# Dense expert phases of a one-layer step: group 0 of `u` by kind of half ahead of the last scores, low halves earlier, second values ahead of second gates, first value halves inside the last groups

**Profiler page.** One profiled execution on the slowest core, in us unless ns is written; L12 is line 12 of the kernel. 1 busy time (PEld: TensorE's weight loads), 2 busy tenths in 40 slices (PEclk: granted clock), 3 DMA queues, 4 the chain that ended last, 5 costly groups with the idle time before them and its releaser, 6 DMA issues.

```text
span 2184.0 us, 35760 instructions
## 1 busy us (share of the span) xinstructions
PE 2068.2 (95%) x14513; PEld 1810.4 (83%) x14513; DVE 1531.0 (70%) x2655; ACT 757.8 (35%) x940; POOL 611.5 (28%) x515
## 2 busy tenths in 40 slices
PE   7999977778989989999999999999999999999997
PEld 7998866666547779899898899988899999999997
DVE  6526564666237898788998898896767666776676
ACT  5334443343021013344444544454321222122213
POOL 8144537350000000222332242222433223322330
PEclk9999988889999999999999999999999999999999
DMA  5122210020141214677787797779988888888873
GB/s 188 59 55 57 60 37 2 8 81 12 50 149 39 78 48 170 220 256 274 293 321 263 270 358 269 256 257 378 378 312 291 302 310 310 295 300 310 316 261 120
DMA packets 175771, 437.45 MB, mean 200 GB/s; under 512 B 12192, under 2 KB 92832, under 8 KB 165280
## 3 DMA queue, kind: packets, MB, share of 16 engines
q1 hardware_dynamic: 127552, 242.81, 32.1%
q0 software_dynamic: 36864, 134.23, 16.5%
q10 hardware_dynamic: 11232, 58.73, 6.6%
HBM read 368.57 MB, written 67.17 MB: 200 GB/s over the span
## 4 chain that ended last, share of the span: by engine, by line
PE 67%; DVE 14%; ACT 2%; issue 2%; POOL 2%; DMA 0%; ACTq 0%; DVEq 0%; POOLq 0%
PE bank L1904 29%; PE bank L1834 23%; PE bank L1843 3%; PE bank L1739 3%; DVE sc L2444 1%; DVE si L2443 1%; DVE si L2446 1%; DVE isel L2586 1%; DVE sv L2442 1%; DVE sv L2445 1%; DVE u_lo L2451 1%; PE bank L1784 1%; DVE rw_d L2266 1%; DVE sca L2457 1%; PE bank L1376 1%
## 5 line engine op out<-in xcount | busy, mean ns | idle before, releaser
L1834 PE MATMUL bank<-xhi,u_hi 128*128 128x448 f32 x1024 | 386.7, 378 | 9.3 <-DVE u_lo L2451 8.7
L1904 PE MATMUL bank<-w_hi,v_hi 128*128 128x448 f32 x1024 | 378.5, 370 | 5.5 <-DVE w_lo L2689 5.5
L1904 PE MATMUL bank<-w_hi,v_lo 128*128 128x448 f32 x1024 | 378.1, 369 | 0.0
L1904 PE MATMUL bank<-w_lo,v_hi 128*128 128x448 f32 x1024 | 378.1, 369 | 0.0
L761 POOL DMA_INDIRECT sca<-in_pu_rows,pick x128 | 173.6, 1356 | 729.0 <-DVE sdot L2457 444.0
L1834 PE MATMUL bank<-xhi,u_lo 128*128 128x448 f32 x1024 | 376.3, 367 | 0.0
L1834 PE MATMUL bank<-xlo,u_hi 128*128 128x448 f32 x1024 | 375.3, 367 | 0.0
L761 POOL DMA_INDIRECT rows_v<-in_pv,pick x128 | 197.3, 1542 | 440.4 <-DVE xs L2671 393.9
L2695 DVE TENSOR_TENSOR v_lo<-v_raw,v_hi 128x4096 fp32r<-128x4096 f32 x32 | 141.6, 4425 | 184.6 <-ACT v_hi L1199 184.6
L1199 ACT ACTIVATE v_hi<-v_raw 128x4096 fp32r<-128x4096 f32 x32 | 116.1, 3627 | 440.4 <-PE bank L1904 423.3
L1904 PEld LDWEIGHTS bank<-w_hi,v_hi 128*128 128x128 f32 x1024 | 192.9, 188 | 25.2 <-issue 5.8
(11 more groups left out here) (632 smaller groups left out, 3502.9 us busy)
## 6 DMA issues: line engine op xcount, KB each, us to landing
u_raw<-in_pu SPq DMA_DIRECT2D x64, 1024.0 KB, 5.1
v_raw<-in_pv SPq DMA_DIRECT2D x32, 2048.0 KB, 16.8
act_scratch<-actb ACTq DMA_DIRECT2D x64, 448.0 KB, 5.9
gate_scratch<-gst ACTq DMA_DIRECT2D x14, 2048.0 KB, 9.2
wts<-act_scratch SPq DMA_DIRECT2D x32, 896.0 KB, 4.7
gring<-gate_scratch SPq DMA_DIRECT2D x32, 896.0 KB, 8.5
wring<-in_w_q SPq DMA_DIRECT2D x4, 2048.0 KB, 8.7
wp_raw<-in_w_in SPq DMA_DIRECT2D x7, 1024.0 KB, 5.5
```

Of the source, the lines that this page charges most:

```text
L1834: ins = mm(bank[b][:, 0:DS], lhsT, rhs[:, 0:DS], **on)
L1904: ins = mm(bank[c][:, 0:DS], lhsT, rhs[q][:, e, :], **on)
```

**Timings so far.**

- three runs: 2169.95 us median, 2168.93 to 2180.32
- the profiled execution: 2185.72 us, of which the span of instructions 2184.0
- mean granted clock of TensorE: 0.97
- TensorE busy: 2068.2 us, 95% of the span
- VectorE busy: 1531.0 us, 70%
- ScalarE, GpSimd busy: 757.8 us, 611.5 us
- DMA: 437.45 MB, mean 200 GB/s

**Task.**

```
def block(xb):                                   # rows of x, after the norm
    q = (xb @ w_q).reshape(PEER_BLOCK, PEER_HEADS, 2, PEER_QDIM // 2)
    s = jnp.einsum('bhpd,hpkd->bhpk', q, sub_keys)
    sv, si = lax.top_k(s, PEER_TOPK)             # 16 of 128 keys, for 8 heads x 2 halves
    cand = sv[:, :, 0, :, None] + sv[:, :, 1, None, :]
    cv, ci = lax.top_k(cand.reshape(...), PEER_TOPK)
    idx = i1 * N_KEYS + i2                       # 16 of 16384 experts per head
    gate = jax.nn.softmax(cv, axis=-1)
    act = gelu(einsum('bhkd,bd->bhk', u_emb[idx], xb))
    return einsum('bhk,bhkd->bd', gate * act, v_emb[idx])
```

**Change tried.** It has five parts.

1. TensorE computes group 0 by kind of product: all 16 matmuls of `u_hi` by `xhi`, then the 16 with `xlo`, then the 16 with `u_lo`, each with a wait of its own. It does so between `scores(14)` and `scores(15)`, which now stands behind it; group 1 follows, and the loop starts at group 2.
2. ScalarE makes `u_hi` of groups 0 and 1 right after it evicts query tile 14. VectorE makes `xlo` and `u_lo` of group 0 inside the key lists of `j` 13 (ahead of `t` 3), `u_lo` of group 1 behind them, that of 2 ahead of the last list of `j` 14, that of 3 two lists into `j` 15, and that of 4 ahead of the best pairs of row tile 4.
3. Six instead of eight dots of gathered rows stand ahead of group 12; turns 13 and 29 have five instead of four.
4. SP sends the second values ahead of the second gates.
5. In the last groups ScalarE makes the first `v_hi` ahead of the evictions of group 62, and the first `w_hi` behind its store; VectorE makes the first `v_lo` and the first weights ahead of the last two dots. In the sums VectorE makes the second `v_lo` and `w_lo` ahead of the first added rows instead of in the middle of four.

```diff
-HEAD_DOTS, TAIL_DOTS = 8, [3, 2]
-DOTS = [4 if j % 16 > 11 else 2 for j in range(32)] + ...
+HEAD_DOTS, TAIL_DOTS = 6, [3, 2]
+DOTS = [5 if j in (13, 29) else 4 if j % 16 > 11 else 2 for j in range(32)] + ...
@@ SP
             load_acts(1, act_d[1])
-            sp.wait_ge(S("row_used"), SLOTS)
-            load_gates(1, gate_v[1])
             for q in range(2):
                 sp.wait_ge(S(f"u_lo_ready{q}"), UG // 2)
             load_values(1, pv_g[1])
+            sp.wait_ge(S("row_used"), SLOTS)
+            load_gates(1, gate_v[1])
@@ ScalarE
             for j in range(16):
...
+                if j == 14:
+                    split_u(0)
+                    split_u(1)
...
-            split_u(0)
             for g in range(HEAD0):
-                split_u(g + 1)
+                if g:
+                    split_u(g + 1)
...
             for g in range(GATED_END, UG):
                 if g + 1 < UG:
                     split_u(g + 1)
+                if g + 2 == UG:
+                    high_values(0, 0)
                 gelu_tile(g, 0)
-                if g + 1 == UG:
-                    high_weights(0, 0)
                 gelu_tile(g, 1)
                 store_acts(g)
                 if g + 2 == UG:
-                    high_values(0, 0)
+                    high_weights(0, 0)
@@ TensorE
                 scores(j - 1)
-            scores(15)
...
-            pe.sem_inc(S("dots_done"), 2 * GU)
-            pe.wait_ge(S("xlo_ready"), 1)
-            with pe.Fori(0, HEAD0 // 2) as i:
+            pe.wait_ge(S("xhi_ready"), 1)
+            pe.wait_ge(S("u_hi_ready"), 1)
+            for m, (u, x) in enumerate(((u_hi, xhi), (u_hi, xlo), (u_lo, xhi))):
+                if m == 1:
+                    pe.wait_ge(S("xlo_ready"), 1)
+                if m == 2:
+                    pe.wait_ge(S("u_lo_ready0"), 1)
+                for e in range(GU):
+                    if m == 0:
+                        pe.wait_ge(S("qT_ready"), 15 + e)
+                    for kt in range(KD):
+                        ins = mm(bank[2 * e][:, 0:DS], u[:, 0, kt, 128 * e:128 * e + 128], x[:, kt, 0:DS],
+                                 start=m == 0 and kt == 0, stop=m == 2 and kt == KD - 1)
+                    if m == 2:
+                        ins.then_inc(S("dots_done"), 1)
+            scores(15)
+            for e in range(GU):
+                dots(0, 2, 1, e)
+            with pe.Fori(0, HEAD0 // 2 - 1) as i:
                 for q in range(2):
                     for e in range(GU):
-                        dots(i, 2, q, e)
+                        dots(i, 2, 2 + q, e)
@@ VectorE
-            for j in range(14):
+            for j in range(16):
                 dve.wait_ge(S("scores_done"), j + 1)
                 for t in range(5):
+                    if (j, t) == (13, 3):
+                        dve.wait_ge(S("qproj_done"), 16)
+                        dve.wait_ge(S("xhi_ready"), 1)
+                        TT(xlo[:, :, 0:DS], ...).then_inc(S("xlo_ready"), 1)
+                        split_u(0)
+                    if (j, t) in ((14, 4), (15, 2)):
+                        split_u(j - 12)
                     key_list(j, t)
-                dve.sem_inc(S("scores_read"), 1)
+                if j < 14:
+                    dve.sem_inc(S("scores_read"), 1)
+                if j == 13:
+                    split_u(1)
...
-            split_u(3)
             candidates(4)
-            for h in range(5):
-                best_pairs(4, h)
             split_u(4)
-            for h in range(5, 8):
+            for h in range(8):
                 best_pairs(4, h)
             shift_gates(0, 4)
             positions(4)
...
             for j in range(2):
                 split_u(GATED_END + j + 1)
+                if j == 1:
+                    dve.wait_ge(s_gst[0], 16 * (NCH // 2 + 1))
+                    split_v(0)
+                    weights(0)
                 for r in range(sum(TAIL_DOTS[:j]), sum(TAIL_DOTS[:j + 1])):
                     sample_dot(DOT0[-1] + r)
-            dve.wait_ge(s_gst[0], 16 * (NCH // 2 + 1))
-            split_v(0)
-            weights(0)
             split_weights(0)
...
-                    if r == 2 and g + 1 < EG:
+                    if r == (2 if g else 0) and g + 1 < EG:
                         split_v(g + 1)
                         split_weights(g + 1)
                     sample_add(4 * g + r)
```

More of the change, by code:

```diff
@@ L45 @@
 assert QUAD0[-1] == DS // 4
-HEAD_DOTS, TAIL_DOTS = 8, [3, 2]
-DOTS = [4 if j % 16 > 11 else 2 for j in range(32)] + [1 if q == 4 else 2 for q in QUADS[32:45]] + [3] * 4
+HEAD_DOTS, TAIL_DOTS = 6, [3, 2]
+DOTS = [5 if j in (13, 29) else 4 if j % 16 > 11 else 2 for j in range(32)] + [1 if q == 4 else 2 for q in QUADS[32:45]] + [3] * 4
 DOT0 = [HEAD_DOTS + sum(DOTS[:j]) for j in range(len(DOTS) + 1)]
@@ L1119, in _, with split_u @@
                 columns_out(t)
+            def split_u(g):
+                act.wait_ge(s_u[g % 2], 16 * (g // 2 + 1))
+                act.wait_ge(S("dots_done"), GU * (g + 1))
+                act.activation(u_hi[:, g % 2, :, :], u_raw[:, g % 2, :, :], ACT.Copy).then_inc(S("u_hi_ready"), 1)
             for j in range(16):
@@ L1132, in _ @@
                 act.sem_inc(s_gst[q], 16)
-            def split_u(g):
-                act.wait_ge(s_u[g % 2], 16 * (g // 2 + 1))
-                act.wait_ge(S("dots_done"), GU * (g + 1))
-                act.activation(u_hi[:, g % 2, :, :], u_raw[:, g % 2, :, :], ACT.Copy).then_inc(S("u_hi_ready"), 1)
             def gelu_tile(g, e):
@@ L1806, in scores @@
                 ins.then_inc(S("scores_done"), 1)
+            pe.sem_inc(S("dots_done"), 2 * GU)
             scores(0)
```

12 lines of the change are left out of this document (1 added, 11 removed).

**Predicted.** VectorE's queue was taken to pace the head and its chain to `w_lo` to end the tail. Gains of 9.0 − 1.0 + 6.7 = 14.7 us off the median 2169.95 gave 2155.3; forecast 2155.5, 8-in-10 range 2149 to 2165.

**Effect.** The kernel now needs 0.52% less time.

The changed kernel takes 2159.81 us (median of 22 runs, 2153.28 to 2172.70) beside 2173.11 for the kernel before (22 runs, 2167.90 to 2184.75): 13.3 us less by the medians. The recorded ratio of the runs, which is not that of the medians (0.9939), is 0.9948 (95% interval 0.9931 to 0.9965), so 7.6 to 15.0 us less. The forecast was 2155.5, a gain of 14.7.

What follows compares the result with a forecast made beforehand.

Steps and rivals of the forecast that it cites:

- Head: Dense phase up to group 12: of 16.9 us lost, 9.0 us gained, 8 to 10 by the bounds.
- The wait at group 5: Head: TensorE newly waits 5.8 us for `u_lo` of group 5, with 2.1 us of slow clock behind it.
- group 8: Head: `u_lo` of group 8 is done at 880.2 and needed at 880.6, so no wait.
- No wait at group 12: Head: two dots fewer bring `u_lo` to about 916, TensorE comes at 920; the 4.05 us wait and its slow clock go.
- Fifth dots: Turns 13 and 29 of the one-hots: each fifth dot costs TensorE 0.5 us, 1.0 us lost in all.
- landing time: Fifth dots' gathered rows: with landing time L TensorE waits L − 5.9; landings 4.2 to 14.1 us, median 6.6.
- Rival 1: Turns 13 and 29: rows landing in 10 us cost 11 us instead of 1; 2165 us, chance 0.13.
- Rival 4: Turns 13 and 29: landings of 14.1 us cost 29 us, slower than before; 2183 us, chance 0.04.
- Tail: Last dots to first sums: TensorE waits 0.9 us instead of 5.5, at full clock; 6.7 us gained.
- Rival 2: Sums: second gates come late, 4 us of wait and 2 of slow clock; 2161 us, chance 0.11.
- Loads of weights: Group 0 on TensorE: order by kind loses no shared load; the skill's rule would lose 16 loads, 3 us.
- The level: Whole kernel: 14.7 us off the profiled execution gives 2171.0, off the median of the runs 2155.3.

Runs made afterwards that it cites:

- experiment 7: The changed kernel run again, unchanged: 2158.06 us, ratio to the kernel before 0.9918.
- Experiment 9: The changed kernel with only `u_lo` of group 5 moved, to behind four best pairs: 2154.90 us in one execution.
- experiment 1: The kernel before with the head's reorder alone, sample dots and tail as before: ratio to the kernel before 0.9968.
- experiment 3: The changed kernel with the sample dots as before, eight in the head and four in turns 13 and 29: ratio to the kernel before 0.9946.
- experiment 10: The changed kernel with the second values' low halves behind two sample adds in group 0 of the sums: 2162.05 us in one execution.
- experiment 6: The changed kernel with SyncE's old order, second gates ahead of second values: 2169.02 us, ratio to the kernel before 0.9973.
- experiment 4: The changed kernel with `u_lo` of group 5 after four best pairs and later ones one step earlier: 2148.39 us, ratio to the kernel before 0.9881.

**Why the prediction was right.**

*Head, 9.0 forecast, 8.6 to 9.9 measured.* The steps held one by one. `xlo` ended at 791.3 and the second kind started at 791.82, so the margin forecast (0.8) was 0.5. `u_lo` of group 5 came 2.1 us earlier than before, 2.3 by the forecast. The wait at group 5 is 6.2 us instead of 5.8, its half clock 2.0 (2.3 in experiment 7) instead of 2.1; group 8, with 0.4 us to spare by the forecast, is not waited for. Experiment 9 shows why the sum held: what VectorE has to do before a group sets the time, whichever group shows the wait.

*No wait at group 12.* Right, and the reason too: experiments 1 and 3 bring it back, 4.4 and 3.2 us, with the two dots.

*Fifth dots, 1.0 forecast, 1.5 to 2.0 measured.* The two waits are 0.62 and 0.84 us instead of 0.5 each (0.97 and 0.76 in experiment 7) and make up most of it. The term that was mis-sized is the landing time: 6.7 and 6.8 us from gather to dot, a little more than the median, where I took a little less. Rivals 1 and 4, landings of 10 us and more at these two places, didn't come. Their mechanism did once, two turns behind the first place: the wait of 2.48 us in experiment 9, whose turns cost 3.4 to 3.9 us more than those with four dots, would by the prediction's own words count against it.

*Tail, 6.7 forecast, 6.5 to 7.0 measured.* The first sum waited 0.80 us instead of 0.9, at clock 1.00. Rival 2 (second gates late) fell: `w_lo` of group 1 had 5 us to spare, and 2 where gates landed late (experiment 10). The margin ahead of the first sum is as thin as forecast: in experiments 3 and 6 the first `w_lo` was waited for 0.9 us, and in experiment 10 2.0. There the gates came late, and the stretch from the last dot to the 97th sum (23.5 us) is 3.7 to 4.1 less than before; the prediction had put 4 on that case. The sum took the new order of the loads for granted: it priced the later gates and gave the values no term, and without that order nothing of the tail's gain is left (experiment 6).

*Loads of weights.* The order by kind loses no shared load: the trace after has 1024 loads of each kind as well, and group 0 took 9.76 us (788.50 to 798.26) and a later group without a wait 9.81. The Trainium skill (TensorE: Matmul & The Clock Gate, "Part 2: What happens when you issue a matmul") lets one load serve many matmuls; no kernel here makes use of that, so the 3 us that the rule would have taken were not there to lose.

*The level.* The sum was set against the profiled execution (2171.0) and against the median (2155.3). The profile after came at 2155.4, 15.6 below the first number: 12 us of the sums' pace and 4 ahead of the first projection were in the first profile of before and not in that of after. Taking the term off the median was the right choice; that the first profile after fell on 2155.4 too is luck, as the other runs show. Of the 4.5 us to the measured median of 2159.8, 3.2 are the level (2173.1 over 22 runs of before, where the prediction had 2169.95 from three) and 1.4 the gain; both are within the spread of the runs.

**What to carry to other kernels.**

Where an engine with a fixed queue paces another, moving one late instruction forward can only move the wait (experiment 9: 0.2 to 0.5 us of 8); give every later item of that queue the place at which its input is there (experiment 4: 8.3 us). Computing by kind of operand ahead of a stage hides the making of the second operand, at no cost where every matmul loads its weights anyway. When early work is moved into a tail, move the DMA that feeds the next group as well (experiment 6: 9.9 us of the sums), and look at what stands behind the waiting instruction on its own engine.

**What was not expected of the hardware.**

The same program ran its 3072 sums at 0.2067 us per matmul in one profiled execution and at 0.2027 in two others, at granted clock 1.00 and nearly the same DMA load, which is 12.2 us of 2170. The dots have the like: groups 6 to 11 ran at 0.2044 in most executions and at 0.2067 in experiments 6 and 10, whose sums then ran at 0.2027 where nothing held them up. So the pace can change within an execution. Nothing in the profile shows a cause; it stayed open, and no experiment was aimed at it beyond showing that the kernel before has both. A granted clock under 1.00 followed every wait of TensorE of 4 us or more in the rows above (`w_lo`, `u_lo` at groups 0, 5 and 12). Behind waits of 3.2 us it came once (experiment 9, 0.76 over 7 us) and stayed away once (experiment 3, 1.00 from 923 to 930); it came behind one of 2.0 (experiment 10) and not behind one of 2.48 (experiment 9, 1.00 from 1115 to 1121).
